# Mixing each chunk of a product while the next one is computed, and moving memory units

### Which function is being tuned?

```python
h = rms_norm_2(x, norm_mix) @ even_w_in                 # 256 x 4240
y_a = dsa_mixer(h[..., :880], ...)
y_b = rwkv7_mixer(h[..., 880:], ...)

def dsa_mixer(h, ...):
    c_q, c_kv, k_rope, k_idx, w_idx = split_cols(h, [512, 256, 32, 64, 16])
    c_q, c_kv, k_idx = rms_norm_2(c_q), rms_norm_2(c_kv), rms_norm_2(k_idx)   # the latents' norms
    ...                                     # q, index scores, top-k, softmax over the chosen keys

def rwkv7_mixer(h, mu, w0, w2, a0, a2, g2, k_k, k_a, r_k, ...):
    hm = h + (token_shift(h) - h) * mu      # the token-shift mix
    r, k, v, wl, al, gl = split_cols(hm, [1024, 1024, 1024, 64, 64, 160])
    log_w = -softplus(-(w0 + tanh(wl) @ w2)) - 0.5      # lora products
    decay = exp(-exp(log_w))
    a = sigmoid(a0 + al @ a2)
    g = sigmoid(gl) @ g2
    kk = k * k_k; kk = kk * rsqrt(max(sum(kk * kk), 1e-24))
    k = k * (1.0 + (a - 1.0) * k_a)
    ...                                     # scan over the 256 tokens, norm, bonus, gate

def memory_cross_attention(xn, memn, wq, wkv, wo):
    kv = memn @ wkv                         # the memory units: here 256 x 2048 @ 2048 x 1024 a layer
    ...
```

### What was edited?

The token-shift mix is done for each chunk of the input product under the next one: GpSimd requests the shifted rows and the row of `mu` chunk by chunk, and VectorE mixes chunk c-1 at the sixth slot of chunk c, and the last chunk behind the product. The latents' sums and norms are done under chunks 2 to 5, and their turns under chunk 7. The lora weights and the rows `w0`, `a0` are loaded during the index scores and the attention, and the two lora inputs are turned as one block. The memory units that stood between attention and recurrence go behind the lora products of each tile and behind the decay products of the first; the turns of the memory for the second layer go behind the decay products of the second.

```diff
-        w_sh = view(18720, TT, 3360)
+        mix_sh = [view(16672 + 1024 * i, TT, CH) for i in range(2)]
+        mix_mu = [view(18720 + 512 * i, CH) for i in range(2)]
+        MIX = range(A_COLS // CH, -(-EVEN_COLS // CH))
+        mix_cols = lambda c: slice(max(c * CH, A_COLS), min((c + 1) * CH, EVEN_COLS))
         w_ar = view(18720, 8, NRC, 2, RC)
         w_bk = view(22816, 8, NRC, 2, RC)
         w_row = view(0, 5, B_W)
-        w_mu = [view(6144, 2048), view(25440, 1312)]
         w_t = view(5120, 3, B_W)
         w_t4 = view(26912, B_W)
         w_lt = view(27936, 4, P)
-        w_w2 = view(28448, 2, B_W)
+        w_w2 = view(28960, B_W)
...
-            pool.wait_ge(sem("even_h"), L.due("even_h"))
+            for c in MIX:
+                cs, b = mix_cols(c), c % 2
+                n = cs.stop - cs.start
+                if c - 2 in MIX:
+                    pool.wait_ge(sem("mix_done"), L.due("mix_done"))
+                dma(mix_mu[b][:, 0:n], row(I["rwkv_mu_2"][0, cs.start - A_COLS:cs.stop - A_COLS], n), f"shift_in{b}")
+                pool.wait_ge(sem("even_h"), L.due("even_h"))
+                for t in range(TT):
+                    dma(mix_sh[b][1:P, t, 0:n], hb[0:P - 1, t, cs], f"shift_in{b}")
+                dma(mix_sh[b][0:1, 1, 0:n], hb[P - 1:P, 0, cs], f"shift_in{b}")
             for t in range(TT):
                 for h in range(2):
                     dma(mem_raw(t, h), I["mem_2"][0, t * P:(t + 1) * P, h * 1024:(h + 1) * 1024], "mem_in")
-            pool.wait_ge(sem("dsa_part"), L.due("dsa_part", 5))
-            dma(w_sh[1:P, 0], hb[0:P - 1, 0, A_COLS:], "shift_in0")
             pool.wait_ge(sem("kt_ready"), L.due("kt_ready"))
-            dma(w_mu[0], row(I["rwkv_mu_2"][0, 0:2048], 2048), "dve_load")
+            dma(w_w2[0:64, :], I["rwkv_w2_2"][0], "w2_in")
+            dma(w_w2[64:128, :], I["rwkv_a2_2"][0], "w2_in")
             pool.wait_ge(sem("bias_ready"), L.due("bias_ready"))
-            dma(w_mu[1], row(I["rwkv_mu_2"][0, 2048:3360], 1312), "dve_load")
+            for j, name in ((0, "w0"), (3, "a0")):
+                dma(w_row[:, j], row(I[f"rwkv_{name}_2"][0], B_W), "w2_in")
             pool.wait_ge(sem("dsa_done"), L.due("dsa_done"))
-            dma(w_sh[0:1, 1], hb[P - 1:P, 0, A_COLS:], "shift_in")
-            dma(w_sh[1:P, 1], hb[0:P - 1, 1, A_COLS:], "shift_in")
-            for j, name in enumerate(("w0", "a0", "k_k", "k_a")):
+            for j, name in ((1, "k_k"), (2, "k_a")):
                 dma(w_row[:, j], row(I[f"rwkv_{name}_2"][0], B_W), "rwkv_in")
             dma(w_row[:, 4], row(I["rwkv_r_k_2"][0].rearrange("h d -> (h d)"), B_W), "rwkv_in")
-            dma(w_w2[0:64, 0], I["rwkv_w2_2"][0], "rwkv_in")
-            dma(w_w2[0:64, 1], I["rwkv_a2_2"][0], "rwkv_in")
             for t in range(TT):
...
                 g_prev = gemms["b1_1"][-1]
-                gemm(g_in, feat_lhs(feat_e), parts=True, between=(3, lambda: turn_x(g_prev, x4_b1, 3)))
-
-                pe.wait_ge(sem("dsa_part"), E.due("dsa_part"))
-                for t in range(TT):
+                def turn_latents(c, s):
+                    if c != 7 or s not in (2, 5):
+                        return
+                    t = s // 3
+                    if t == 0:
+                        pe.wait_ge(sem("dsa_part"), E.due("dsa_part"))
                     turn([hb[:, t, j * P:(j + 1) * P] for j in range(4)])
                     turn([hb[:, t, 512 + j * P:512 + (j + 1) * P] for j in range(2)])
                     turn([d_kid[:, t, :], hb[:, t, 768:800]])
+
+                gemm(g_in, feat_lhs(feat_e), parts=True, between=(3, lambda: turn_x(g_prev, x4_b1, 3)), each=turn_latents)
...
                 attend(dsa_units())
-                mem_kv(0, 0, 1)
-                mem_kv(0, 1, 0)
                 rwkv()
...
             def rwkv():
-                pe.wait_ge(sem("rwkv_in"), 16 * 7)
+                pe.wait_ge(sem("w2_in"), 16 * 4)
                 for t in range(TT):
                     pe.wait_ge(sem("lora_ready"), E.due("lora_ready"))
-                    turn([hb[:, t, WL0:WL0 + 64], hb[:, t, AL0:AL0 + 64]])
+                    turn([hb[:, t, WL0:WL0 + P]])
                     pe.wait_ge(sem("lora_t"), E.due("lora_t"))
-                    for j in range(2):
+                    for rs in (slice(0, 64), slice(64, P)):
                         for half in range(2):
                             bank = begin("dve_free")
-                            pe.matmul(bank[:, :], w_lt[0:64, j, :], w_w2[0:64, j, half * CH:(half + 1) * CH],
+                            pe.matmul(bank[:, :], w_lt[rs, 0, :], w_w2[rs, half * CH:(half + 1) * CH],
                                             start=True, stop=True).then_inc(sem("unit_full"), E.up("unit_full"))
+                    mem_kv(0, t, 1)
                     pe.wait_ge(sem("sig_ready"), E.due("sig_ready"))
                     for half in range(2):
                         bank = begin("act_free")
...
                                        start=True, stop=True)
                     mm.then_inc(sem("unit_full"), E.up("unit_full"))
                     if t == 0:
-                        mem_kv(0, 1, 1)
+                        mem_kv(0, 1, 0)
+                    else:
+                        turn_mem()
                     pe.wait_ge(sem("arbk_ready"), E.due("arbk_ready"))
                     for a in (w_t[:, 1, :], hb[:, t, R0:R0 + B_W], w_t4, hb[:, t, K0:K0 + B_W]):
                         for h in (0, 4):
                             turn([a[:, (h + j) * P:(h + j + 1) * P] for j in range(4)])
-                turn_mem()
-                pe.wait_ge(sem("rwkv_in"), 16 * 9)
+                pe.wait_ge(sem("rwkv_in"), 16 * 5)
                 for t in range(TT):
                     turn([hb[:, t, GL0:GL0 + P], hb[:, t, GL0 + P:GL0 + 160]])
...
-                    if c == 6 and t == 1:
+                    if c in MIX and t == 1:
                         act.wait_ge(E.last_sem(), E.last_count())
-                        act.nop().then_inc(sem("lat_in"), E.count("lat_in"))
+                        act.nop().then_inc(sem("even_h"), E.count("even_h"))
+                    if c == 3 and t == 1:
                         root(6)
                 evac(g_in, to_hb)
-                act.wait_ge(E.last_sem(), E.last_count())
-                act.nop().then_inc(sem("even_h"), E.count("even_h"))
+                act.wait_ge(sem("mix_done"), E.due("mix_done", len(MIX)))
                 evac(g_uq, lambda c, cs, t, bank: f(d_q[:, t, c * CH:(c + 1) * CH], bank, ACT.Copy) \
                     .then_inc(sem("act_free"), E.up("act_free")))
...
                 act.wait_ge(sem("rstd_ready"), E.due("rstd_ready"))
+                for u in range(TT):
+                    f(hb[:, u, GL0:GL0 + 160], hb[:, u, GL0:GL0 + 160], ACT.Sigmoid) \
+                        .then_inc(sem("act_step"), E.up())
+                for u in range(TT):
+                    f(hb[:, u, WL0:WL0 + 64], hb[:, u, WL0:WL0 + 64], ACT.Tanh) \
+                        .then_inc(sem("lora_ready"), E.up("lora_ready"))
                 mem_kv(0, 0, 0)
                 attend(dsa_units())
-                mem_kv(0, 0, 1)
                 for t in range(TT):
-                    if t == 0:
-                        act.wait_ge(sem("mix_done"), E.due("mix_done"))
-                        for u in range(TT):
-                            f(hb[:, u, GL0:GL0 + 160], hb[:, u, GL0:GL0 + 160], ACT.Sigmoid) \
-                                .then_inc(sem("act_step"), E.up())
-                    f(hb[:, t, WL0:WL0 + 64], hb[:, t, WL0:WL0 + 64], ACT.Tanh) \
-                        .then_inc(sem("lora_ready"), E.up("lora_ready"))
-                    if t == 0:
-                        mem_kv(0, 1, 0)
                     skip("unit_full", 4)
                     act.wait_ge(sem("pre_sig"), E.due("pre_sig"))
                     f(w_t[:, 0], w_t[:, 0], ACT.Sigmoid).then_inc(sem("act_step"), E.up())
                     f(w_t4, w_t4, ACT.Sigmoid).then_inc(sem("sig_ready"), E.up("sig_ready"))
                     root(B_H)
+                    mem_kv(0, t, 1)
                     banks = [take("unit_full") for _ in range(3)]
+                    if t:
+                        mem_turned(1)
                     act.wait_ge(sem("einv_go"), E.due("einv_go"))
                     for half in range(2):
                         ins = f(w_t[:, 2, half * CH:(half + 1) * CH], banks[half][:, :], ACT.Exp, scale=DECAY)
...
                             scale=-DECAY).then_inc(sem("act_free"), E.up("act_free"))
                     f(w_t[:, 0], w_t[:, 0], ACT.Exp, scale=-DECAY).then_inc(sem("eexc_ready"), E.up("eexc_ready"))
                     if t == 0:
-                        mem_kv(0, 1, 1)
-                mem_turned(1)
+                        mem_kv(0, 1, 0)
                 act.wait_ge(sem("kbv_out"), E.due("kbv_out", 16 * 6 * TT))
...
+                LATENTS = ((0, 512), (512, 256), (800, 64))
```

(90 more changed lines are left out.)

### Where does the old version spend its time?

The page is one execution under the profiler, slowest core; times in us unless marked ns, Lnnn a source line. Parts: engine busy times, 40 slices in busy tenths (PEclk is TensorE's granted clock), DMA queues, the critical chain, the costliest instruction groups (busy, mean ns, idle before and its releaser), DMA issues. The chain is left out here.

```text
span 4355.6 us, 49940 instructions
## 1 busy us (share of the span) xinstructions
PE 4027.1 (92%) x20147; PEld 3131.1 (72%) x20147; DVE 2208.4 (51%) x3245; ACT 1663.5 (38%) x2299; POOL 140.2 (3%) x246
## 2 busy tenths in 40 slices
PE   6699999999899999987889999999996899999998
PEld 2466657778787788543677888888875777888887
DVE  6711124453655664476355554455557455554554
ACT  4221123232443354321234553454452445544543
POOL 2000001000000000002110000000000000000000
PEclk9799999999999999987679999999997999999999
DMA  9566555312364266443234665665661545656664
GB/s 355 188 213 208 188 181 184 101 65 97 113 200 145 78 215 185 139 129 101 81 114 136 177 185 192 183 186 188 201 225 42 182 162 155 187 189 189 186 198 161
DMA packets 351941, 719.18 MB, mean 165 GB/s; under 512 B 24478, under 2 KB 26874, under 8 KB 346858
## 3 DMA queue, kind: packets, MB, share of 16 engines
q1 hardware_dynamic: 331872, 637.74, 46.1%
q0 software_dynamic: 18192, 76.35, 5.2%
q10 hardware_dynamic: 1672, 2.24, 0.1%
HBM read 686.33 MB, written 26.48 MB: 164 GB/s over the span
## 5 line engine op out<-in xcount | busy, mean ns | idle before, releaser
L2276 DVE TENSOR_TENSOR ring_r<-ring,ring_r 128x1024 fp32r<-128x1024 f32 (+1 forms) x984 | 1189.6, 1219 | 1629.8 <-ACT ring_r L1534 1621.2
L1534 ACT ACTIVATE ring_r<-ring 128x1024 fp32r<-128x1024 f32 (+1 forms) x984 | 1029.8, 1054 | 1789.1 <-DMA ring<-in_w_in 586.2
L874 PE MATMUL acc<-ring_r,feat_hi 128*128 128x512 f32 x5120 | 1605.5, 395 | 38.0 <-DVE modc L2660 11.8
L874 PEld LDWEIGHTS acc<-ring_r,feat_hi 128*128 128x128 f32 x5120 | 959.0, 189 | 290.1 <-DVE ring_r L2276 35.6
L874 PE MATMUL acc<-ring_r,feat_lo 128*128 128x512 f32 x2560 | 1003.0, 392 | 0.0
L874 PE MATMUL acc<-ring_r,hid_t_hi 128*128 128x512 f32 x2048 | 631.1, 389 | 0.0
L874 PEld LDWEIGHTS acc<-ring_r,feat_lo 128*128 128x128 f32 x2560 | 484.4, 189 | 103.4
L874 PEld LDWEIGHTS acc<-ring_r,hid_t_hi 128*128 128x128 f32 x2048 | 383.6, 188 | 79.1
L874 PE MATMUL acc<-ring_r,hid_t_lo 128*128 128x512 f32 x1024 | 398.5, 389 | 0.0
L874 PE MATMUL acc<-ring_r,feat_e_hi 128*128 128x512 f32 (+1 forms) x1088 | 332.0, 388 | 17.1 <-DVEq L2366 9.5
L874 PEld LDWEIGHTS acc<-ring_r,feat_e_hi 128*128 128x128 f32 x1088 | 204.7, 191 | 58.5 <-issue 12.2
(11 more groups left out here) (475 smaller groups left out, 3266.0 us busy)
## 6 DMA issues: line engine op xcount, KB each, us to landing
ring<-in_ffn_up SPq DMA_DIRECT2D x256, 512.0 KB, 3.7
ring<-in_ffn_down SPq DMA_DIRECT2D x256, 512.0 KB, 3.8
ring<-in_w_mod SPq DMA_DIRECT2D x192, 512.0 KB, 5.5
ring<-in_w_in SPq DMA_DIRECT2D x176, 512.0 KB, 3.8
ring<-in_w_out SPq DMA_DIRECT2D x64, 512.0 KB, 3.6
ring<-in_even_w_in SPq DMA_DIRECT2D x64, 512.0 KB, 3.6
ring<-in_xattn_wkv SPq DMA_DIRECT2D x32, 512.0 KB, 4.5
ring<-in_even_w_out SPq DMA_DIRECT2D x32, 512.0 KB, 3.7
```

The costliest lines, as they stand in the source:

```text
L874: mm = pe.matmul(bank[0:l.shape[-1], 0:width], l, r, start=(kk == 0 and j == 0), stop=(kk == g.kt - 1 and j == len(terms) - 1))
L1534: f(ring_r[:, slot, 0, 0:kt, 0:width], ring[:, slot, 1, 0:kt, 0:width], ACT.Copy) \
L2276: tt(lo, raw, hi, ALU.subtract).then_inc(sem("w_lo"), E.up("w_lo"))
```

### What were the times without the change?

| what | value |
|---|---|
| median of 3 runs | 4354.99 us (lowest 4349.46) |
| the profiled execution's own time | 4357.36 us |
| its span | 4355.6 us |
| TensorE busy | 4027.1 us (92%) |
| VectorE busy | 2208.4 us (51%) |
| ScalarE busy | 1663.5 us (38%) |
| mean granted clock of TensorE | 0.944 of full speed |

### Did it help?

About level: a run takes 0.4% less time than it did.

The changed kernel takes 4336.21 us (median of 7 runs), the kernel before 4354.83 us in the same comparison: the ratio is 0.996, with a 95% interval of 0.9949 to 0.9972. That is 18.6 us faster, within the 2% that the forecast counts as no change. The profiled execution took 4340.11 us with a span of 4338.3 us. One run of each kernel lay far above its others (4662.61 us of the changed kernel, 6621.17 us of the kernel before) and isn't used in the ratio.

The account below looks back on a forecast made before the run. TensorE was taken to set the kernel's end, VectorE the stretch from attention to first lora adds. Terms: -35 + 8 + 1 + 11 - 2 = -17 us, 2 taken off for clock: 4340 us, 4322 to 4356 in 8 of 10 cases.

Parts of the forecast that it names:

- attention's end to the keys' product: After the attention: without the mix and a memory unit, the products of keys start at 1898, 35 us earlier.
- back at the gate products: Second tile: of the 11 us added ahead of its exponentials, 2 us come back at the gate products.
- clock in the new wait: TensorE's clock falls in the new wait; 2 us are taken off the predicted gain for it.
- The 12.27 us of waiting: After the mix, from 1915.5: VectorE waits 12.27 us until TensorE has ended a memory unit; the change removes that unit there.
- The three rows of constants: Requested when the attention is done; shifted rows there landed 11.7 us later, three rows are less data, so start at 1898.
- The front: Behind the input product: next product waits an estimated 9 us for the last mix, transposes add 2 to 3; together +8.
- The second tile: Memory unit doesn't quite fit, and ScalarE copies the turned memory (5.95 us) before the exponentials: +11 us.
- The first tile's +1: The 15 us memory unit fits under the 13 us from adds to exponentials plus the wait for rows: +1 us.
- The way to the other side: Under the input product: late shift transfers stall the weights' split, 4 us in each of eight chunks, ending at 4372 us.

### Why was the prediction right?

The change took 18.6 us off (4354.83 to 4336.21 us, ratio 0.996, interval 0.9949 to 0.9972). The prediction was 4340 us with a range of 4322 to 4356 and no change beyond 2%. In what follows the keys' product is VectorE's first operation of the recurrence behind the lora adds, turns are transposes on TensorE, and the zeroing is a memset of VectorE's. The main cause: after the attention VectorE had to mix 3360 columns of both tiles for 26.7 us, and TensorE had to compute two memory units that took 39.9 us, side by side and ahead of the recurrence's first products. With both taken out of there, the stretch from the attention's end to the keys' product fell from 44.95 to 8.70 us; nearly half of those 36.25 us is given back elsewhere.

The terms, counted between the same operations in the traces before and after:

| term | predicted | measured |
|---|---|---|
| attention's end to the keys' product | -35 | -36.25 (44.95 to 8.70) |
| VectorE's zeroing ahead of the input product to the attention's end | +8 | +7.86 (295.46 to 303.32) |
| first tile's exponentials | +1 | 0 (15.71 to 15.70) |
| first tile's exponentials to the second tile's keys' product | none | -1.65 (23.33 to 21.68) |
| second tile's exponentials | +11 | +10.65 (15.72 to 26.37) |
| back at the gate products | -2 | +0.1 (41.36 to 41.46, second tile's exponentials to the first masked product) |
| clock in the new wait | +2 | part of the second line |
| sum | -15 | -19.3 (436.53 to 417.23) |

- **Neither part does it alone.** With the mix moved and the units left, the kernel took 4350.44 us (5.4 us less than before), with VectorE waiting 27.30 us for TensorE. With the units moved and the mix left it took 4355.59 us against 4355.88, no difference. With both and the memory's turns in their old place, 4331.52 us, 24.4 us less. The two parts were parallel paths of one stretch, so either alone left the other as the wait: from the attention's end to the keys' product the mix alone, which takes its transfers along, was worth 13.2 us, the units alone 8.4 us, both together 36.25 us. The units alone lost their 8.4 us again, since TensorE, idle for 27.61 us under the mix, came to the lora products at a clock of 0.50, computed the moved unit behind them and was late for the exponentials of both tiles (4.75 and 5.1 us).
- **The 12.27 us of waiting.** The prediction read them as TensorE ending a memory unit, which is so, but not as what made it late. With the mix and its transfers moved away, two units took 27.6 us; in the kernel before they took 39.9 us, because the second waited 8.1 us for weights while the shift transfers and the rows of constants filled the DMA engines (share 1.04 of the window, 337 GB/s), and its clock fell to 0.80. The weights landed a median of 21.6 us after their issue there, and 7.1 us without those transfers. The forecast did not suffer, since both the mix and the units left the stretch. The mix on VectorE and the lateness of TensorE had one source: the same late work asked for the transfers.
- **The three rows of constants.** Requested when the attention is done, they were taken to land some 10 us after it; VectorE could go on after 8.70 us, with 4.14 us of it waiting. The step was right to 1.3 us.
- **The front.** The 9 us for the last chunk's eviction, transfer and mix were an estimate without a row behind it, and TensorE stood idle for 8.96 us between the two products. The +7.86 are 4.64 us there (4.32 to 8.96), 1.84 us by which the input product became longer with the 16 transposes in it (185.94 to 187.78), and 1.4 us behind the wait, of which the first product has 1.3 (36.30 to 37.61, at a clock of 0.67 in place of 0.86 between 1770 and 1780). The prediction had +8 for the first two and +2 for the clock, so both were somewhat high. With the signal given ahead of the last mix the idle time was 2.40 us and the kernel took 4332.88 us. What is left of it is the mix of the last chunk but one, hidden until then under the last chunk's transfer.
- **The second tile.** The wait for the exponentials went from 2.67 to 13.34 us. With the turns of the memory alone put back it was 6.84 us: 6.5 us are the 16 copies and what leads to them in ScalarE's order, and 4.2 us are the memory unit that now stands ahead of the decay products. The forecast of +11 named both, without a size for either.
- **The step that missed** is the 2 us that were to come back at the gate products once the turns of the memory had left that place. Nothing came back: from VectorE's zeroing of the operands to the first masked product it was 24.97 us before and after. The turns had been hidden there: with them alone put back, the stretch from the second tile's exponentials to the masked products was 41.57 us against 41.46 without them. So their move was pure cost. Here the prediction counted a piece's own duration as freed, and not what the next step waited for.
- **The first tile's +1** was 0: the memory unit of 14.00 us ran under VectorE's chain entirely, since TensorE came straight from the attention at full clock (1.00) and VectorE started 4.14 us late.
- **A term that wasn't in the sum** is the -1.65 us between the tiles. Most of it is VectorE's wait for the store of the first tile's operands, 5.39 us before and 4.10 after.
- **The way to the other side** that was named, late shift transfers that stall the weights' split in every chunk, did not happen. TensorE was busy for all of the 50 us between 1700 and 1750, VectorE waited for no transfer between 1600 and 1752, and only the last two chunks' mixes, which stand behind the last split, waited for one (5.45 and 5.55 us).

The measured terms sum to 4.3 us more than was forecast, and the medians' 18.6 us lie between the two. Executions of one kernel differ by more than some of these terms (4331.23 to 4345.29 us for the changed kernel), so the whole kernel's time agrees with their sum only roughly. In the two profiled executions the unchanged part ahead of the zeroing is 4.4 us shorter after the change, and the part behind the first masked product 6.5 us longer (2326.6 to 2333.0 us). That the second is no cost of the change isn't shown by itself, but it was anywhere from 2325.7 to 2333.7 us in the six profiled executions, and 2328.7 us both with the memory's turns put back and with the early signal, whose late parts are those of the changed kernel. Between the zeroing and the masked products, the one execution profiled of each kernel gives -8.0 us for the mix alone, +0.6 for the units alone, -19.3 for the change, -26.6 with the memory's turns put back and -26.0 with the early signal.

### What carries over to other kernels?

Where two engines work side by side ahead of a step, look at both before one is relieved: here taking 26.7 us of work off VectorE shortened the stretch by 13.2 us, taking 39.9 us off TensorE by 8.4, and the two together by 36.25. Work that is moved under another stage is free only in the middle of it: the last chunk stays exposed with its transfer's latency, so let the next step wait for what it reads and not for that chunk. And before a piece is moved out of a gap, see whether it cost anything there.

### What did the hardware show that was not expected?

- Waiting VectorE and late weights can have one cause. Between 1901 and 1915 the shifted rows, the constants and the weights took 1.04 of the DMA engines' time, and a memory unit took 26 us from the end of the one before; without those transfers two took 27.63 us, 13.8 each.
- Idle TensorE made the moved units dearer. After 27.61 us of idle time the granted clock was 0.50, the lower level of 1.2 GHz, and eight records of lora products took 7.19 us, where the same eight took 3.70 us at a clock of 1.00. The Trainium skill ("TensorE: Matmul & The Clock Gate", Part 1) says the same: half clock is the state after idleness, and activity lifts it. This trace agrees. By taking units away from before the recurrence, a kernel can lose in clock what it wins in order.
- The changed kernel's lora products take less time at the same clock: eight records of 64x512 took 1.99 us, against 3.70 us before, both at 1.00. Both inputs used to stand on partitions 0 to 63; now the second has partitions 64 to 127, and the records of the two begin in pairs some 0.01 us apart, where before each began 0.43 us after the last.
